# A hybrid encoder block on eight cores: weights on one hardware queue, or on two

### What is the reference?

```python
mod = silu(c) @ w_ada + b_ada                         # six vectors of 1024
shift1, scale1, gate1, shift2, scale2, gate2 = split(mod, 6)
h = normalize(x) * (1 + scale1) + shift1
proj = h @ w_in + b_in                                # 1024 x 2560
mix_a = fourier_mixer(proj[..., :256])                # FFT over tokens and channels
mix_b = dilated_attention(rope(q), rope(k), v)        # 12 heads of 64
mix = concat([mix_a, mix_b]) @ w_out + b_out
x = layer_norm(ALPHA * x + (1 + gate1) * mix)
h = normalize(x) * (1 + scale2) + shift2
q = h @ w_peer_q                                      # then 8 heads, 2 halves
sub = q . subkeys                                     # top 16 of each, then of the sums
expert_ids, gates = ...                               # 128 experts for each token
y = sum(gate * gelu(peer_u[id] . h) * peer_v[id])     # gathered rows of 16384 experts
x = layer_norm(ALPHA * x + (1 + gate2) * y)
```

### What was edited?

The ada pieces, the second half of the last projection quarter, the even half matrices and everything after them are issued by SyncE; the other projection halves and the odd half matrices 9, 11, 13 and 15 by ScalarE, in between its own computing. The waits before each transfer are the same or later ones.

```diff
-            for n in (*range(16), PEERQ, PEERQ + 1, GATE2, GATE2 + 1):
+            for n in (0, 2, 4, 6):
+                sp.dma_start(piece[n][:, :], ada1[n // 2]).then_inc(in_piece[n], 16)
+            sp.wait_ge(pe_wcs, 1)
+            sp.dma_start(piece[7][:, WEND:], win[3, :, WEND:]).then_inc(in_piece[7], 16)
+            for n in (8, 10, 12, 14, PEERQ, PEERQ + 1, GATE2, GATE2 + 1):
                 slot = piece[n % 8]
-                if n == 7:
-                    sp.wait_ge(pe_wcs, 1)
-                if n in (8, 10, 12, 14):
+                if n <= 14:
                     sp.wait_ge(pe_win, (n - 8) // 2 + 1)
...
@@ scalar
             act.dma_start(xqs[:, :], xq).then_inc(in_xq, 16)
+            def win_half(q, kk):
+                c = slice(WEND * kk, WEND * kk + WEND)
+                act.dma_start(piece[WIN[q]][:, c], win[q, :, c]).then_inc(in_half[q] if kk == 0 else in_piece[WIN[q]], 16)
+            def mid_odd(n):
+                act.wait_ge(pe_win, (n - 9) // 2 + 1)
+                act.dma_start(piece[n % 8][:, 0:4096], wmid[n - 8]).then_inc(in_piece[n], 16)
+            for q in range(3):
+                win_half(q, 0)
+                win_half(q, 1)
             act.wait_ge(in_small, 32)
...
             act.wait_ge(pe_wcs, 1)
+            win_half(3, 0)
             act.activation(wcs[:, :], bank(5), ACT.Copy).then_inc(wcs_ok, 1)
...
             for q in range(4):
                 k = 2 * q + 1
                 upper_weights(q, 0)
+                if q >= 2:
+                    mid_odd(2 * q + 5)
                 act.wait_ge(mod_ok, q + 1)
...
+            mid_odd(13)
             act.wait_ge(pe_qT, 1)
...
-            act.wait_ge(pe_win, 4)
+            mid_odd(15)
             act.activation(zt[:, :], bank(6, 192, 320), ACT.Copy).then_inc(zt_ok, 1)
```

More of the change, by code:

```diff
@@ L277, in _ @@
                     sp.wait_ge(pe_z, 1)
[L278 to L283, removed]
+                if n == PEERQ + 1:
                     sp.dma_start(slot[:, 0:2048], wmid[n - 8, :, 0:2048]).then_inc(in_half[4], 16)
                     sp.dma_start(slot[:, 2048:4096], wmid[n - 8, :, 2048:4096]).then_inc(in_piece[n], 16)
+                    sp.wait_ge(pe_kT, 4)
+                    sp.dma_start(skT[:, :], skt).then_inc(in_sk, 16)
                 else:
                     sp.dma_start(slot[:, 0:4096], wmid[n - 8]).then_inc(in_piece[n], 16)
-                if n == PEERQ + 1:
-                    sp.wait_ge(pe_kT, 4)
-                    sp.dma_start(skT[:, :], skt).then_inc(in_sk, 16)
             sp.wait_ge(final_ok, 1)
```

### What does the profiler show before the change?

How to read it: one execution, slowest core, us unless ns; L and a number is a source line. 1 busy time by engine, 2 the same in 40 slices (tenths; PEclk the granted TensorE clock), 3 DMA queues, 4 the chain that set the end, 5 groups by cost and what they waited for, 6 DMA issues and landing times.

```text
span 255.9 us, 2996 instructions; the slowest of 8 cores (253.2 to 255.9 us)
## 1 busy us (share of the span) xinstructions
PE 153.7 (60%) x1146; PEld 88.9 (35%) x1146; DVE 143.1 (56%) x330; ACT 50.0 (20%) x103; POOL 67.8 (26%) x79
## 2 busy tenths in 40 slices
PE   6397999679975897899864552633333333433241
PEld 3156976457754674576432120000000000000000
DVE  1169549693897347614216998644545454444454
ACT  2223350602406014330123003000000000000020
POOL 4088730613307000000000750432323222200000
PEclk9999999959999597999999775555555555555555
DMA  6999999999999999999999799999999999999920
GB/s 170 292 302 364 323 340 341 333 327 328 345 358 335 350 341 341 325 346 329 343 340 327 260 292 295 353 338 339 328 346 346 338 323 356 343 330 344 301 95 20
DMA packets 9664, 80.27 MB, mean 314 GB/s; under 512 B 1385, under 2 KB 1833, under 8 KB 2354
## 3 DMA queue, kind: packets, MB, share of 16 engines
q1 hardware_dynamic: 4608, 46.16, 53.6%
q0 software_dynamic: 4736, 33.62, 39.2%
q10 hardware_dynamic: 306, 0.30, 0.4%
HBM read 79.95 MB, written 0.13 MB: 313 GB/s over the span
## 4 chain that ended last, share of the span: by engine, by line
DMA 44%; DVE 25%; PE 19%; issue 5%; ACT 3%; SPq 1%; POOL 0%; POOLq 0%; DVEq 0%; ACTq 0%
DMA experts<-peer_uv,ids 28%; DMA skT<-skt 9%; PE PS L814 8%; DVE acc L521 6%; DMA slot<-ada 6%; DVE experts L718 3%; PE PS L800 3%; DVE win_lo L527 2%; PE PS L870 2%; PE PS L792 2%; DVE hT_lo L565 2%; PE PS L999 2%; DVE wsel L721 1%; ACT hT_hi L409 1%; ACT ht L405 1%
## 5 line engine op out<-in xcount | busy, mean ns | idle before, releaser
L999 PE MATMUL PS<-experts,wsel 128*32 128x256 f32 x256 | 34.6, 634 | 63.9 <-DVE wsel L721 63.9
L357 POOL DMA_INDIRECT experts<-peer_uv,ids x32 | 30.5, 952 | 108.9 <-DVE ids L683 56.8
L718 DVE CUSTOM_DVE_ANT_0 experts<-experts,PS 128x1024 f32<-128x1024 f32 x32 | 39.1, 1221 | 35.1 <-DMA experts<-peer_uv,ids 35.1
L999 PEld LDWEIGHTS PS<-experts,wsel 128*32 128x32 f32 x256 | 6.5, 140 | 91.9 <-DVE wsel L721 91.9
L345 POOL TENSOR_TENSOR win_lo<-slot,win_hi 128x1024 fp32r<-128x1024 f32 x8 | 20.0, 2502 | 35.0 <-ACT win_hi L394 34.9
L814 PE MATMUL PS<-win_hi,hT_hi 128*128 128x512 f32 x48 | 23.0, 480 | 8.0 <-DVE win_lo L527 7.6
L870 PE MATMUL PS<-slot,csilr 128*32 128x256 f32 x256 | 19.9, 466 | 6.5 <-DMA slot<-wmid 6.5
L471 ACT ACTIVATE act_w<-dots 128x1 f32<-128x1 f32 x32 | 6.5, 203 | 85.2 <-DVE dots L718 85.2
L521 DVE SCALAR_TENSOR_TENSOR acc<-slot,csil,acc 128x512 f32<-128x512 f32 x28 | 21.1, 752 | 1.0
L814 PE MATMUL PS<-win_lo,hT_hi 128*128 128x512 f32 x48 | 21.4, 446 | 0.0
L814 PE MATMUL PS<-win_hi,hT_lo 128*128 128x512 f32 x48 | 21.2, 441 | 0.0
(11 more groups left out here) (184 smaller groups left out, 196.1 us busy)
## 6 DMA issues: line engine op xcount, KB each, us to landing
slot<-wmid SPq DMA_DIRECT2D x11, 2048.0 KB, 22.9
slot<-win SPq DMA_DIRECT2D x8, 1280.0 KB, 37.6
slot<-ada SPq DMA_DIRECT2D x4, 2048.0 KB, 32.3
slot<-wmid SPq DMA_DIRECT2D x2, 1024.0 KB, 21.2
hn<-x SPq DMA_DIRECT2D x2, 512.0 KB, 5.6
skT<-skt SPq DMA_DIRECT2D x1, 512.0 KB, 24.3
experts<-peer_uv,ids POOLq DMA_INDIRECT x32, 24.2
const<-table SPq DMA_DIRECT2D x1, 378.0 KB, 9.3
```

The source lines that it names most:

```text
L357: pool.indirect_dma_start(expert(n), None, peer_uv, bass.IndirectOffsetOnAxis(ap=ids[:, n:n + 1], axis=0))\
L718: dve.tensor_tensor_reduce(out=u, in0=u, in1=PS[:, 2048:3072], scale=1.0, scalar=0.0, op0=ALU.mult, op1=ALU.add, accum_out=dots[:, n:n + 1 ...
L999: last = mm(quad(2, 0, j), wsel3[:, n, :], expert_v(n)[:, QC * j:QC * j + QC], start=n == 0, stop=n == GATHERS - 1)
```

### How fast was the old version?

| | |
|---|---|
| time, median of 3 | 257.27 us (257.17 to 257.29) |
| profiled execution, its time and the span of its slowest core | 257.7 us, 255.9 us |
| spans of the 8 cores | 253.2 to 255.9 us |
| PE, DVE, ACT, POOL busy | 153.7, 143.1, 50.0, 67.8 us |
| moved by DMA, mean rate | 80.27 MB, 314 GB/s |
| hardware queue of the weights (q1) | 46.16 MB, 53.6% of the engines' span |
| queue of the gathers (q0) | 33.62 MB, 39.2% |
| chain that ended last | DMA 44%, DVE 25%, PE 19%, issue 5%, ACT 3% |

### What was expected?

The end was taken to hang on the first expert numbers near 140 us. 5 us later less 3 us slack gave 2 us, some uncertain, taken as 257.3 + 1.7 = 259.0 us, range 255.9 to 262.3.

### Faster or slower?

Slower: a run takes 1.6% more time than it did.

The changed kernel takes 261.87 us (median of 4 runs, 260.03 to 264.37) where the kernel before takes 257.23 us (257.17 to 257.29). The ratio is 1.0162, with a 95% interval of 1.0109 to 1.0215: slower by about 4.2 us. Slow executions, with one die over 1% longer at a lower clock or the time over 1.5% above the kernel's fastest, count in no ratio here: the run of 264.37 us is one, and the profiled one of the kernel with the odd half matrices back on SyncE is another, so its rows show where something lies and not how long it lasts. The profiled execution took 260.5 us, against 257.7 us before; its slowest core is core 6, as before, and the rows are of that core unless another is named.

What follows compares the result with a forecast made beforehand.

Steps and rivals of the forecast that it cites:

- share its rate and land near 25 us, 6 us late: First ada piece: 7 MB instead of 3.5 MB at 301 GB/s from about 2 us, landing near 25 us, not 19.2 us.
- 1 us would be absorbed before the second ada piece: Between first and second ada piece: some 1 us of the first piece's 6 us delay is absorbed.
- ScalarE's own issues of transfers put back as much: ScalarE's program: its own transfer issues, about 0.5 us each, add back the 1 us absorbed; projection and attention come 5 us later.
- some 3 us would be slack: Second root done at 123.3 us, modulation waiting for weights until 126.2 us: about 3 us of the delay is taken up.
- the landing of the subkeys was almost tied with the computing: Before the expert numbers: the query copy at 134.66 us is almost tied with the subkeys' landing at 135.3 us.
- landings go by bytes and hardly move: Late weights and subkeys: landings hardly move, since the queues still hold a few us of work.
- whatever shifts the expert numbers shifts the end one for one: Last stage: the end hangs on the first expert numbers near 140 us, with only the gathers left, the tail unchanged.
- The sum was 5 less 3: Whole kernel: 5 us later less 3 us slack gives 2 us, some uncertain; 257.3 + 1.7 = 259.0 us.
- the change moves about half of the bytes: Hardware queue: no byte removed, about half moved to a second queue, so pieces come side by side.
- The way to the other side: First 20 us: rate rises from 301 towards 340 GB/s, subkeys and numbers 1.3 us earlier, 256.0 us; faster 0.24.

### Why the direction and most of the mechanism were right, and the size too small

The main cause of the loss: the first ada piece (2 MB of modulation weights), which all computing waits for, shares the DMA engines with the projection weights on the second queue. In the profiled execution it lands at 27.05 us instead of 19.22 us. With the projection weights alone put back behind it on SyncE's queue the kernel took 256.18 us against 255.79 us before, no difference; with only the odd half matrices put back it still took 261.79 us; and on one queue, with the ada piece merely set behind the first 2.6 MB of the projection, it took 262.89 us against 256.24 us. An early ada piece alone is not enough: with the second queue held back until it had landed the kernel took 264.94 us against 256.24 us, as the first quarter of the projection, 2.6 MB, then came 9 us late. Computing needs both.

Point by point (VectorE "weighs" each ada piece to form the modulation; the times are core 6's, the slowest in both profiles):

- That the ada piece would share its rate and land near 25 us, 6 us late: right in kind, and 7.8 us in size. The estimate was 7 MB at 301 GB/s; it landed after 7.6 MB at 309 GB/s. That the 6 us came so near is partly luck: they set a computed landing after against a measured one before, and the same working for the kernel before, 3.5 MB at 301 GB/s from 2 us, gives 14 us and not the 19.22 us measured. Taken on both sides it would have said 12 us later, for 3.5 MB more; what came in between was 2.8 MB. The Trainium skill, "DMA: Bandwidth & Descriptors", section "Issuing engines are not separate DMA queues", says that transfers issued by different engines run on the same 16 DMA engines and interleave, and that only issue time is saved. The trace agrees: until then the engines were 97% busy with one queue and 99% with two, and they carried 2.8 MB more before the piece was in.
- That 1 us would be absorbed before the second ada piece and ScalarE's own issues of transfers put back as much: neither shows. The second weighing starts at 46.87 us instead of 39.07 us, the whole 7.8 us later.
- That some 3 us would be slack before ScalarE copies the second modulation at 126.2 us, because it waits for weights: this is the step that failed. The idle of ScalarE there is the product that TensorE computes in that time, not a wait for weights. TensorE's timeline before, at the second statistics and behind:

```profile
122.16 0.40 PE L943 MATMUL PS<-stat,const 128*128 128x24 f32 x2
122.49 3.66 PE L870 MATMUL PS<-slot,csilr 128*32 128x256 f32 x64
126.87 0.66 PE L742 MATMUL PS<-const,mod 128*128 128x128 f32 x4 [0.72 <-ACT mod L451]
...
132.61 1.07 PE L968 MATMUL PS<-slot,h2T 128*32 128x256 f32 x16 [0.96 <-DMA slot<-wmid]
...
135.41 0.67 PE L982 MATMUL PS<-skT,qpT 64*32 64x128 f32 x32 [0.79 <-DMA skT<-skt]
```

and after:

```profile
129.26 0.40 PE L955 MATMUL PS<-stat,const 128*128 128x24 f32 x2
129.59 3.66 PE L882 MATMUL PS<-slot,csilr 128*32 128x256 f32 x64
133.97 0.66 PE L754 MATMUL PS<-const,mod 128*128 128x128 f32 x4 [0.72 <-ACT mod L463]
...
135.96 3.66 PE L980 MATMUL PS<-slot,h2T 128*32 128x256 f32 x64 [1.11 <-DVE h2T L644]
...
141.03 0.67 PE L994 MATMUL PS<-skT,qpT 64*32 64x128 f32 x32 [0.47 <-ACT qpT L471]
```

  The 64 matmuls of shift2 start behind the statistics in TensorE's order and take 3.66 us in both kernels, with no wait for their weights. Nothing was absorbed there. What was absorbed: 1.2 us in the expert query's product (from its first matmul to ScalarE's copy of the result 4.9 us before and 3.7 us after), as 0.96 us of waiting for the last query weights vanishes; 0.3 us where the subkeys were waited for; and 0.7 us between the second weighing and the second modulation. So of 7.8 us, 5.6 reached the first gather.
- That the landing of the subkeys was almost tied with the computing, and that landings go by bytes and hardly move: right, they land at 135.5 us instead of 135.3 us. But this was only a floor. Computing fell behind it and then set the time alone.
- That whatever shifts the expert numbers shifts the end one for one: wrong in this profile. The first gather is 5.6 us later and the span 2.8 us longer. 45.8 MB had moved by then before and 46.3 MB after, so less was left beside the gathers (1.4 us); the other 1.4 us came with a rate of 325 instead of 321 GB/s, as this core's rate before was the lowest of the eight. On the median of the cores the stage is 1.8 us shorter with the same rate, 326 GB/s, and 0.7 MB more moved ahead of it.
- The sum was 5 less 3, taken as 1.7 us. Its 5 does not follow from its terms: 6 us, less 1 absorbed, plus 1 put back, is 6. In the profile it is 7.8 less 2.2 less 2.8, that is 2.8 us; by the ratio it is 4.2 us. The lateness was sized too small and the slack too large; what the last stage gave back made up for a part. Without it the time would have left the forecast's range of 255.9 to 262.3 us, near whose upper end 261.87 us lies, and the forecast had no such term: that too is luck.
- That the change moves about half of the bytes: it moves 17.6 MB, 38% of the 46.16 MB of the weights' queue. Nothing rests on it, as only what moves in the first 27 us counts.
- The way to the other side, a rate that rises from 301 towards 340 GB/s in the first 20 us, came only in small part: from 2.5 to 19.24 us the rate is 294 instead of 287 GB/s. The engines were 97% busy there already.

### What carries over to other kernels?

Where one queue already keeps the DMA engines full, as here (97% and more), a second queue brings next to no bandwidth; it mainly changes the order of landing from one piece after the other to side by side, and the piece that is needed first pays with the bytes of the pieces that are not. Let nothing that is needed later run beside such a piece and its partners right behind it; a spare queue is harmless for pieces that have slack, as the odd half matrices here. And before the idle time of an engine is called slack, look at what the engine that released it was doing in it: if that was computing in its own fixed order, there is none.

### What did the runs show of the hardware that was not expected?

The cores of one execution drifted apart once computing set the time. The first gather starts within 138.4 to 140.2 us on the eight cores before, and within 139.6 to 145.8 us after, though the ada piece's landing differs there by 3.1 us only (weighing from 24.0 to 27.1 us). For the two cores farthest apart, 6 and 2, the rest is the granted clock of TensorE. Core 2 starts its second weighing 1.5 us ahead of core 6 (45.36 and 46.87 us), its fourth 1.95 us ahead (75.94 and 77.89 us) and its first gather 6.2 us ahead (139.64 and 145.81 us). From 33 to 67 us core 6 had a clock of 0.68 and 0.66 where core 2 had 1.00 and 0.89, and that cost less than 0.5 us: the way from the second to the third weighing is 14.9 us on both. The other 4.2 us came behind the fourth weighing, more than half of them in the last projection products, which TensorE does without a break (91.57 to 103.97 us on core 6, 88.67 to 98.89 us on core 2). Stretches of core 6, and its first 32 matmuls for gate1:

```profile
86.00:96.00 10.00, 7.64 (x30) 5.74 (x29) 5.97 (x7) 2.00 (x2) 4.51 (x2) 0.50 1.02 335
...
106.41 3.61 PE L882 MATMUL PS<-slot,csilr 128*32 128x256 f32 x32
```

and of core 2 in the same execution:

```profile
83.00:87.00 4.00, 4.00 (x19) 3.36 (x22) 2.84 (x3) 1.58 (x4) 2.38 (x1) 0.59 0.91 295
87.00:110.00 23.00, 19.13 (x172) 13.22 (x170) 16.69 (x42) 8.22 (x19) 2.47 (x1) 1.00 0.99 332
...
101.33 1.93 PE L882 MATMUL PS<-slot,csilr 128*32 128x256 f32 x32
```

The program is the same. On both cores the clock fell 1 to 2 us after a wait of 1.5 us in which TensorE stood idle for the fourth weighing. It stayed at 0.50, that is 1.2 GHz, for 10 us on core 6, and was back at the full 2.4 GHz after 4 us on core 2. At the start of the matmuls for gate1 core 2 is 5.1 us ahead; the first 32 of them take 1.93 us there and 3.61 us on core 6, and behind them it is 6.2 us ahead. For the other cores this is not shown. In the kernel before, the same luck was worth nothing. Core 4 had a clock of 0.95 from 45 to 110 us, against 0.84 to 0.89 on the others, and reached its last modulation early; then TensorE waited for weights:

```profile
124.44 5.35 PE L968 MATMUL PS<-slot,h2T 128*32 128x256 f32 x48 [3.49 <-DMA slot<-wmid]
131.66 1.07 PE L968 MATMUL PS<-slot,h2T 128*32 128x256 f32 x16 [1.87 <-DMA slot<-wmid]
```

Its first gather started at 139.27 us, as the others'. On this core the bound by bytes hid the clock. It could explain why the first four runs of the kernel before agree within 0.12 us and the three after that count in the ratio only within 3.2 us (260.03 to 263.22 us); but when timed again later the kernel before itself spread from 255.4 to 257.4 us over 12 such runs, so this is argued from these cores and not shown for the runs.
